# Seven block products in place of eight in the down projection of an MLP, with its weights prepared two and three stages earlier

## The diff under test

`mlp_down` takes two by two blocks (two quarter chunks, two column halves, two pairs of tiles) and makes seven block products of sums in place of eight (FOURS = 32 rounds of 7 x 2 x 2 x 3 = 84 products; the 17th tile stays with plain products, 30 per chunk). Each round's sums and halves of the hidden operands are made on VectorE and ScalarE, and 14 results of 512 columns are added to the residual. The four sums of `w_down`'s blocks and the halves of all seven operands come from DRAM (`scr["wd"]`), written in 32 pieces earlier: 15 in the gates' stage (one per tile) and 17 in the query projection (one per two groups). For each piece GpSimd's DMA queue loads 512 KB and stores 1792 KB; VectorE makes four sums of 256 columns and a lower half of 1792, ScalarE an upper half of 1792. There are two buffers for loaded pieces and one for the halves.

```diff
 # query_projection (the gates' stage has the same helpers, one piece per tile)
+            @block.gpsimd
+            def _(pool):
+                def load_blocks(n):
+                    if n >= 2:
+                        pool.wait_ge(dlo_ok, n - 1)
+                    else:
+                        pool.wait_ge(wlo_ok, KD)
+                    lower, upper = down_blocks(io, PIECES[n])
+                    pool.dma_start(block_of[n % 2][:, 0:8:7], lower).then_inc(d_in[n % 2], 16)
+                    pool.dma_start(block_of[n % 2][:, 3:6:2], upper).then_inc(d_in[n % 2], 16)
+
+                def store_operands(n):
+                    pool.wait_ge(dlo_ok, n + 1)
+                    pool.dma_start(down_operands(scr, PIECES[n]), halves.bitcast(F32).rearrange("p l s n -> p (l s) n")).then_inc(d_st, 16)
+
+                load_blocks(0)
+                load_blocks(1)
+                for n in range(len(PIECES)):
+                    store_operands(n)
+                    if n + 2 < len(PIECES):
+                        load_blocks(n + 2)
 # ScalarE
+                def down_half(n):
+                    act.wait_ge(dsum_ok, 4 * n + 4)
+                    if n:
+                        act.wait_ge(d_st, 16 * n)
+                    nc.scalar.activation(halves[:, 0], block_of[n % 2][:, 0:7], ACT.Copy).then_inc(dhi_ok, 1)
                         nc.scalar.activation(st[:, n % 4, 0:wide], acc[:, n % 4, 0:wide], ACT.Copy).then_inc(q_ok, 1)
                         if (t := prepared_after(b, m)) is not None:
                             upper_half(t)
+                        if n % 2 and 0 <= n // 2 - 3:
+                            down_half(n // 2 - 3)
 # VectorE
+                def down_sums(n):
+                    o = [block_of[n % 2][:, i] for i in range(8)]
+                    dve.wait_ge(d_in[n % 2], 32 * (n // 2 + 1))
+                    nc.vector.tensor_tensor(o[2], o[7], o[0], ALU.subtract).then_inc(dsum_ok, 1)
...
+                def down_half(n):
+                    dve.wait_ge(dhi_ok, n + 1)
+                    nc.vector.tensor_tensor(halves[:, 1], block_of[n % 2][:, 0:7], halves[:, 0].bitcast(F32), ALU.subtract).then_inc(dlo_ok, 1)
-                for t in range(BT, TILES):
-                    lower_half(t)
+                for b in range(BLOCKS):
+                    for m in range(KD):
+                        n = b * KD + m
+                        if (t := prepared_after(b, m)) is not None:
+                            lower_half(t)
+                        if n % 2 and 0 <= n // 2 - 2 < len(PIECES):
+                            down_sums(n // 2 - 2)
+                        if n % 2 and 0 <= n // 2 - 3:
+                            down_half(n // 2 - 3)
 # mlp_down, the weights and the products
+                def load_weights(q, i):
                     if q:
+                        sp.wait_ge(mm, product(2 * q - 1, ORDER.index(i), 1))
+                    sp.dma_start(w[:, :, i].rearrange("p l f n -> p l (f n)").bitcast(F32),
+                                 scr["wd"][q % CHUNKS][:, :, i].rearrange("p l f n -> p l (f n)")).then_inc(w_in[i], 16)
...
+                def four(d):
+                    q = chunk(d)
+                    for s, i in enumerate(ORDER):
+                        pe.wait_ge(w_in[i], 16 * (q + 1))
+                        pe.wait_ge(alo_ok, 4 * d + i // 2 + 1)
+                        for x in range(2):
+                            if s in (2, 4, 5, 6):
+                                pe.wait_ge(sum_ok, product(d, {2: 0, 4: 2, 5: 1, 6: 4}[s], x))
+                            elif d:
+                                pe.wait_ge(sum_ok, product(d - 1, {0: 6, 1: 5, 3: 3}[s], x))
+                            for f in range(2):
+                                cols = slice((2 * f + x) * P, (2 * f + x + 1) * P)
+                                ins = product3(nc, acc[:, x, PLACE[s]], a[:, d % 2, 0, i, cols], a[:, d % 2, 1, i, cols],
+                                               w[:, 0, i, f], w[:, 1, i, f], s in (0, 1, 3) and f == 0, f == 1, s not in (0, 1, 3))
+                            ins.then_inc(mm, 1)
```

More of the change, by code:

```diff
@@ L83, in product3, with down_blocks, down_operands @@
     return nc.tensor.matmul(out, w_lo, x_hi, start=False, stop=last, skip_group_check=onto)
+def down_blocks(io, n):
+    q, f, half = n // 4, n // 2 % 2, n % 2
+    rows = io["w_down"][0].rearrange("(c k f p) (a b n) -> c f b k p a n", c=8, k=2, p=P, a=2, b=2)[q, f, half]
+    return rows[0], rows[1]
+def down_operands(scr, n):
+    q, f, half = n // 4, n // 2 % 2, n % 2
+    return scr["wd"][q].rearrange("p l i f n -> p (l i) f n")[:, :, f, 256 * half:256 * half + 256]
 def identity_matrix(nc, pool, ident, filled, done):
@@ L1241, in gate_and_output_projection @@
         glu_raw = x[:].rearrange("p a (k n) -> p (a k) n", k=2)
+        PIECES = range(0, 15)
+        flat = raw[:].rearrange("p k n -> p (k n)")
+        block_of = [flat[:, 2048 * i:2048 * i + 2048].rearrange("p (s n) -> p s n", s=8) for i in range(2)]
+        halves = flat[:, 4096:4096 + 3584].bitcast(F32R).rearrange("p (l s n) -> p l s n", l=2, s=7)
+        d_in, dsum_ok, dhi_ok, dlo_ok, d_st = [sem(f"d_in{i}") for i in range(2)], sem("dsum"), sem("dhi"), sem("dlo"), sem("d_st")
         glu_ps = ps("glu", [P, 2, 512])
@@ L1527, in query_projection @@
         mm, q_ok, q_st = sem("mm"), sem("q"), [sem(f"q_st{i}") for i in range(4)]
+        PIECES = range(15, 32)
+        flat = raw[:].rearrange("p k n -> p (k n)")
+        block_of = [flat[:, 2048 * i:2048 * i + 2048].rearrange("p (s n) -> p s n", s=8) for i in range(2)]
+        halves = flat[:, 4096:4096 + 3584].bitcast(F32R).rearrange("p (l s n) -> p l s n", l=2, s=7)
+        d_in, dsum_ok, dhi_ok, dlo_ok, d_st = [sem(f"d_in{i}") for i in range(2)], sem("dsum"), sem("dhi"), sem("dlo"), sem("d_st")
         SIZES = (4, 4, 3, 3, 3)
@@ L1571, in _, with load_blocks, store_operands, down_half @@
                     sp.wait_ge(q_st[i], BLOCKS * KD // 4 * 16)
+            @block.gpsimd
+            def _(pool):
+                def load_blocks(n):
+                    if n >= 2:
+                        pool.wait_ge(dlo_ok, n - 1)
+                    else:
+                        pool.wait_ge(wlo_ok, KD)
+                    lower, upper = down_blocks(io, PIECES[n])
+                    pool.dma_start(block_of[n % 2][:, 0:8:7], lower).then_inc(d_in[n % 2], 16)
+                    pool.dma_start(block_of[n % 2][:, 3:6:2], upper).then_inc(d_in[n % 2], 16)
+                def store_operands(n):
+                    pool.wait_ge(dlo_ok, n + 1)
+                    pool.dma_start(down_operands(scr, PIECES[n]), halves.bitcast(F32).rearrange("p l s n -> p (l s) n")).then_inc(d_st, 16)
+                load_blocks(0)
+                load_blocks(1)
+                for n in range(len(PIECES)):
+                    store_operands(n)
+                    if n + 2 < len(PIECES):
+                        load_blocks(n + 2)
+                pool.wait_ge(d_st, 16 * len(PIECES))
             @block.scalar
             def _(act):
+                def down_half(n):
+                    act.wait_ge(dsum_ok, 4 * n + 4)
+                    if n:
+                        act.wait_ge(d_st, 16 * n)
+                    nc.scalar.activation(halves[:, 0], block_of[n % 2][:, 0:7], ACT.Copy).then_inc(dhi_ok, 1)
                 def upper_half(t):
@@ L2520, in mlp_down @@
         sb, ps = room.sb, room.ps
+        w = sb("w", [P, 2, 7, 2, 512], F32R)
+        a = sb("a", [P, 2, 2, 7, 512], F32R)
+        one = sb("one", [P, 2, 2, 2, P], F32R)
         g_last = sb("g_last", [P, D])
@@ L2525, in mlp_down @@
         xs = sb("xs", [P, XT, D])
[L2526 to L2530, removed]
+        raw = sb("raw", [P, 2, 7, 512])
+        raw_one = sb("raw_one", [P, 2, 2, P])
+        acc = ps("acc", [P, 2, 3, 512])
+        one_ps = ps("one", [P, 2, 512])
@@ L2536, in mlp_down @@
+        mm, sum_ok, one_mm, one_ok = sem("mm"), sem("sum"), sem("one_mm"), sem("one")
         sumsq, var, rstd, y_ok = sem("sumsq"), sem("var"), sem("rstd"), sem("y")
[L2538 to L2571, removed]
+        FOURS = 2 * CHUNKS * 2
@@ new lines, in mlp_down, with pair, slot @@
+        product = lambda d, s, x: 14 * d + 2 * s + x + 1
+        chunk = lambda d: d // 2
+        finishing = lambda d: 0 <= d < FOURS and chunk(d) % CHUNKS == CHUNKS - 1
+        def pair(d, x):
+            return 4 * (d // (2 * CHUNKS)) + 2 * (d % 2) + x
+        def slot(d, x, e):
+            return 2 * (pair(d, x) % 4) + e
+        DONE = [2 * p + e for p in range(4) for e in range(2)] + [TILES - 1] + [2 * p + e for p in range(4, 8) for e in range(2)]
+        turn = lambda block: DONE.index(block)
@@ L2600, in load_rows @@
[L2600 to L2629, removed]
@@ L2630, in _ @@
-                sp.dma_start(g_last[:], io["g_final"].partition_broadcast(P)).then_inc(gl_in, 16)
[L2631 to L2641, removed]
```

(193 more changed lines are left out.)

157 lines of the change are left out of this document (74 added, 83 removed).

## What the kernel has to compute

```python
x = x + concat(pool_mixer, s5_mixer) @ w_out        # the gates' stage
x = x + cross_attn(rmsnorm(x), mk, mv, w_q, w_o)    # begins with the query projection
hm = rmsnorm(x, g_mlp)
x = x + jnp.square(jax.nn.relu(hm @ w_up)) @ w_down
y = rmsnorm(x, g_final)
```

## Where the time went without the edit

| | before |
|---|---|
| median of 3 runs | 2887.8 us |
| the profiled execution: its time, its span | 2884.86 us, 2882.9 us |
| TensorE matmul busy, share of the span | 2660.2 us, 92% |
| VectorE busy, ScalarE busy | 1430.6 us (50%), 988.2 us (34%) |
| GpSimd busy | 91.3 us (3%) |
| DMA, mean over the span | 156 GB/s |
| DMA queue of GpSimd (q0), whole kernel | 4736 packets, 13.11 MB |
| gates' stage, 560 to 740 us: tiles normed (line 1437) | 13 |
| same, 570 to 610 us: VectorE, ScalarE busy | 12.65, 11.64 of 40 us |
| same: DMA share and rate | 0.35, 117 GB/s |
| query projection, 840 to 880 us: VectorE, ScalarE busy | 3.68, 7.32 of 40 us |
| same: DMA share and rate | 0.29, 88 GB/s |
| down stage, 2160 to 2860 us: VectorE, ScalarE busy | 310.97, 136.41 of 700 us |
| same: DMA share and rate | 0.34, 102 GB/s |

### One profiled run, no edit

The page is one execution under the profiler, slowest core; times in us unless marked ns, Lnnn a source line. Parts: engine busy times, 40 slices in busy tenths (PEclk is TensorE's granted clock), DMA queues, the critical chain, the costliest instruction groups (busy, mean ns, idle before and its releaser), DMA issues. The chain is left out here.

```text
span 2882.9 us, 36142 instructions
## 1 busy us (share of the span) xinstructions
PE 2660.2 (92%) x14103; PEld 2335.9 (81%) x14103; DVE 1430.6 (50%) x2271; ACT 988.2 (34%) x1812; POOL 91.3 (3%) x197
## 2 busy tenths in 40 slices
PE   7998896999799698799589999999989999999998
PEld 7986564888589687588589999999978888888887
DVE  5873463332311265256466666667744444544444
ACT  4231223332321254334355655556632121221111
POOL 0003000000000000000000000000000000000001
PEclk9999997999899799899799999999999999999999
DMA  5445986343532544467764383474363323623322
GB/s 161 124 140 146 250 206 203 103 140 132 200 106 65 195 148 160 153 241 293 281 221 130 121 284 121 139 244 144 128 233 103 102 89 102 212 84 92 95 81 66
DMA packets 374628, 449.48 MB, mean 156 GB/s; under 512 B 83773, under 2 KB 315517, under 8 KB 371964
## 3 DMA queue, kind: packets, MB, share of 16 engines
q1 hardware_dynamic: 349708, 424.85, 45.9%
q0 software_dynamic: 4736, 13.11, 1.5%
q10 hardware_dynamic: 20016, 9.21, 1.1%
HBM read 295.16 MB, written 151.94 MB: 155 GB/s over the span
## 5 line engine op out<-in xcount | busy, mean ns | idle before, releaser
L81 PE MATMUL s_ps_acc<-s_ops,s_w_hi 128*128 128x384 f32 (+1 forms) x1344 | 440.9, 328 | 38.5 <-DMA s_ops<-scr_h 27.8
L82 PE MATMUL s_ps_acc<-s_ops,s_w_hi 128*128 128x384 f32 (+1 forms) x1344 | 440.2, 328 | 0.0
L83 PE MATMUL s_ps_acc<-s_ops,s_w_lo 128*128 128x384 f32 (+1 forms) x1344 | 440.1, 327 | 0.0
L81 PE MATMUL s_ps_acc<-s_w_hi,s_a_hi 128*128 128x512 f32 x1088 | 424.2, 390 | 13.3 <-DVE s_w_lo L2695 11.3
L82 PE MATMUL s_ps_acc<-s_w_lo,s_a_hi 128*128 128x512 f32 x1088 | 424.0, 390 | 0.0
L83 PE MATMUL s_ps_acc<-s_w_hi,s_a_lo 128*128 128x512 f32 x1088 | 423.9, 390 | 0.0
L2710 DVE TENSOR_TENSOR s_xs<-s_xs,s_ps_acc 128x1024 f32<-128x1024 f32 x136 | 165.9, 1221 | 388.4 <-PE s_ps_acc L83 388.4
L81 PEld LDWEIGHTS s_ps_acc<-s_ops,s_w_hi 128*128 128x128 f32 x1344 | 254.4, 189 | 40.0 <-DMA s_ops<-scr_h 28.6
L82 PEld LDWEIGHTS s_ps_acc<-s_ops,s_w_hi 128*128 128x128 f32 x1344 | 254.4, 189 | 0.0
L83 PEld LDWEIGHTS s_ps_acc<-s_ops,s_w_lo 128*128 128x128 f32 x1344 | 254.2, 189 | 0.0
L81 PEld LDWEIGHTS s_ps_acc<-s_w_hi,s_a_hi 128*128 128x128 f32 x1088 | 204.8, 188 | 56.3 <-issue 13.9
(11 more groups left out here) (347 smaller groups left out, 4483.2 us busy)
## 6 DMA issues: line engine op xcount, KB each, us to landing
s_raw<-in_w_up_dram SPq DMA_DIRECT2D x96, 512.0 KB, 5.0
s_a<-scr_a SPq DMA_DIRECT2D x64, 512.0 KB, 5.0
s_raw<-in_w_down_dram SPq DMA_DIRECT2D x64, 512.0 KB, 3.7
scr_h<-s_hs SPq DMA_DIRECT2D x17, 1792.0 KB, 7.7
scr_a<-s_c SPq DMA_DIRECT2D x32, 768.0 KB, 4.4
s_ops<-scr_h SPq DMA_DIRECT2D x28, 768.0 KB, 10.4
s_x<-in_x_prompt_dram SPq DMA_DIRECT2D x32, 512.0 KB, 4.6
scr_a<-s_c SPq DMA_DIRECT2D x16, 640.0 KB, 3.7
```

The source lines that it names most:

```text
L81: nc.tensor.matmul(out, w_hi, x_hi, start=first, stop=False, skip_group_check=onto)
L82: nc.tensor.matmul(out, w_hi, x_lo, start=False, stop=False, skip_group_check=onto)
L83: return nc.tensor.matmul(out, w_lo, x_hi, start=False, stop=last, skip_group_check=onto)
```

## Measured

Run time went up by 3.6%.

| | before | after |
|---|---|---|
| median of 4 runs each | 2885.99 us (2879.49 to 2890.31) | 2987.61 us (2985.77 to 2991.02) |
| ratio, 95% interval | | 1.0355 (1.0333 to 1.0378) |
| span of the profiled execution | 2882.9 us | 2986.0 us |
| VectorE busy | 1430.6 us | 1740.4 us |
| last tile normed in the gates' stage | 756.2 us | 785.7 us |

The change is slower by 101.6 us, and the marks say where. The two stages that prepare the weights lose 130.0 us (971.9 to 1101.9), some 30 to 33 in the gates' stage and 97 in the query projection. From the attention to the start of the down stage nothing is lost or won (130.0 late at the keys, 128.3 at the MLP's first product, 130.0 at the down stage's first product). The down stage gives back 27 us (2986.0 - 2882.9 = 103.1, in place of 130.0).

The account below looks back on a forecast made before the run. It took TensorE to bound the down stage and a store-and-load loop to bound the query projection: 2888 - 53 (down stage) + 83 (query projection) + 8 (gates' stage), about 2925 us, with 2845 to 2985 us holding it 8 times in 10.

Parts of the forecast that it names:

- A step of 13.5 us in the query projection, 83 us lost: Query projection: store, load, four sums and a lower half close a loop; 16 steps x 13.5 us against 133 us.
- 9 to 10: Query projection: us for a 1792 KB store (7.7 us) and the 512 KB load behind it (3.7 us alone) together.
- The 133 us that the sum sets against the turns: Query projection: the time set against 16 steps x 13.5 us, giving about 83 us lost.
- 8.6 us for two groups: Query projection before the change: 40 groups in 167 us, so 8.6 us for two.
- 8 us in the gates' stage, because the loop nearly fits the tile: Gates' stage: a tile takes about 13.8 us, so the loop nearly fits; 8 us allowed as loss.
- 53 us gained in the down stage: Down stage: 73 us of products saved, some 20 us given back, about 53 us gained.
- the 20 us to be given back: Down stage: loss from close VectorE work, few result banks and norms at group ends, start and tail included; some 20 us.
- VectorE, forecast near its limit: Down stage: VectorE needs some 16.5 us per round against 18.3 us of products.
- The first product at 2155.84 us: Down stage before the change: 3264 products run from 2155.84 to 2868.74 us, 0.218 us each.
- The 73 us that 336 products were said to be worth: Down stage: 336 products fewer x 0.218 us, 73 us gone if TensorE stays fed.
- The strongest way to the other side: Query projection: loads and stores overlap until a step fits 8.6 us; kernel near 2835 us; faster by over 0.2% at 0.31.

## Looking back

### Why the change was slower, and where the prediction went wrong

**The main cause.** A piece of w_down passes through a closed loop: GpSimd's queue stores the halves and loads the next piece behind that store, VectorE makes the sums, ScalarE and VectorE the halves, and only then do the buffers come free for the next store and load. In the query projection one turn took 14.3 us on average, where the products of two column groups, to which it is tied, take 9.0 us. VectorE and ScalarE waited in program order for the transfers (152 and 168 us), held up operands and result banks, and TensorE followed. With a third buffer for the pieces and a second one for the halves, all work and traffic unchanged, a turn took 9.0 us and the whole kernel 2899.65 us in place of 2987.61: 88 us less. In the gates' stage the same loop cost 26 us: with the store reading from a tensor outside the loop and the loads issued ahead of it the kernel took 2961.54 us. The two make 114 of the 130 us that these stages lost; the down stage's gain of some 27 us brings the 130 down to the 101.6 us that the kernel is slower.

**Faster or slower.** The prediction held that the preparation would cost more than the seven products give back, by this loop: right, and shown by those two runs. It forecast 2925 us with 2845 to 2985 as range; the time came out 2.6 us above the range. The mechanism was right, and three terms of the sum were too kind, by some 65 us together.

- *A step of 13.5 us in the query projection, 83 us lost.* Measured 97 us, of which the loop cost 86 and a tail that the sum leaves out 11. Sixteen turns took 229.4 us, not 216. In a steady turn of 14.0 us, 10.2 pass from the store's issue to the first sum, which the sum put at 9 to 10: the store took 8.8 us to land, not the 7.7 read from a store of the same size that SyncE issues, and GpSimd was occupied 2.5 us with issuing a store and two loads. Another 0.3 us pass from the end of the lower half to the next issue. The 133 us that the sum sets against the turns are wrong as well: they do not follow from its own 8.6 us for two groups (16 x 8.6 is 138), and the same sixteen pairs of groups took 143.4 us before. By luck this slip raised the forecast loss by 10 us and hid most of the 13 us by which the turns were under-sized. The tail: the attention waits for the store of the last piece, and even with the deeper buffers it begins 18.8 us after the last copy of results, before the change 7.8.
- *8 us in the gates' stage, because the loop nearly fits the tile.* Measured 30 to 33 us. The step that failed is comparing the loop with the mean tile of 13.8 us. The tiles before were long and short by turns, then 12.1 us each, and even the loop's quickest turns there, 14.0 us, do not fit those: the late tiles took mostly 13.8 to 14.8 us. Earlier, turns in which VectorE waited for a load (9 of 15 pieces in the whole stage, 36.7 us) alternate with turns in which the tile's own work stood in front of the piece, for here the loop is threaded through the norm and the residual of each tile in program order; four of the long tiles grew by 4 to 7 us, and the mean turn was 15.9 us. That threading is read from the trace and was not tested by itself. A loop that about equals the mean step did not fit.
- *53 us gained in the down stage.* Measured 26.5 us, with the down stage changed alone (2857.53 us against 2884.07). The count was right: 336 products fewer, and a triple of them every 0.68 us as before. What was too small is the 20 us to be given back, start and tail included: it was some 50. The products span 711 us where 2928 of them at 178 per 40 us need 658, so some 53 us are lost in stalls, where the kernel before lost some 10 (743.5 us against 733); and the tail is 6 us longer, with four tiles to norm at the end in place of one. The loss is not where the prediction saw the pressure: VectorE, forecast near its limit, is 82% busy in the steady part and costs TensorE nothing. It lies at the ends: 86 products missing in the first 40 us, 80 at the change of the tile group, 7 to 8 per 40 us for the 17th tile's turns. The first is an order of loads: with the second round's hidden operands loaded ahead of 4 MB of weights the kernel took 2976.27 us, 11 us less. The other two were not tried; there the trace shows VectorE waiting for residual rows (6.6 us at 2627) and TensorE for the 17th tile's operands.
- *The first product at 2155.84 us.* That is the first row of the down stage in the profile's chain of waits, which lists only its longest pieces; it is not the first product of the stage. By tile the products of before begin at 2130.0, so one takes (2873.5 - 2130.0) / 3264 = 0.228 us, not 0.218. The 73 us that 336 products were said to be worth should have been 77; by luck this misreading brought the forecast nearer to the measured time.

**The strongest way to the other side** was named as loads and stores overlapping until a step fits 8.6 us. With more buffers in the query projection that does happen (a step of 9.0 us, which is the products' own pace), but only because the buffers allow it, and it ends at 2899.65 us, still 0.6% slower than before: gates' stage, tail and a down stage at half its gain leave nothing over.

**The landing times.** On GpSimd's queue the 1792 KB stores landed in 8.8 us (median). The 256 KB loads landed in 2.9 us at the shortest and in 8.4 to 8.5 us (median) behind a store; issued ahead of the store, in the run with the gates' loop taken away, in 3.9 and 4.3 us (medians of the two loads of a piece). The Trainium skill, page "DMA: Bandwidth & Descriptors", section "Anatomy of one DMA — SWDGE (gpsimd) path", fits a transfer on this queue by 2.0 us + bytes / 436 GB/s, an estimate from that page of 6.2 us for the store and 2.6 us for a load: the trace comes near it for the load and not for the store. Its section "Queues, rings and completion order" says, of the queues of SyncE and ScalarE, that on each DMA engine descriptors are consumed in ring order; on GpSimd's queue the 8.4 us behind a store and the 3.9 us ahead of it agree with such an order.

### What to carry to other kernels

Work put into an engine's idle share is free only if its own loop (transfer in, work, transfer out, buffer free) is shorter than the step of the stage that hosts it; add up that loop with issue times and landings, not the engines' busy shares, and treat a loop equal to the mean step as too long. Where two kinds of buffers close such a loop, deepen both: one alone moved the step from 14.3 to 13.1 or 14.1 us, both to 9.0. And in a queue that works in order, what the in-order engine asks for first belongs first, ahead of megabytes that are needed later.

### What the runs showed of the hardware that was not expected

The DMA engines carried 329 to 335 GB/s at a share of about 1 for 80 us beside products that lost nothing (the 40 copies span 167.2 us with and without the traffic), and 390 GB/s in one window of 40 us in which 1 MB loads of weights ran. After a pause of 13 us at the start of the down stage the products of the changed kernel start 0.43 us apart, from the third product until 2265.3 us, and from then on 0.23 us apart. The granted clock is 0.50 from 2260.0 to 2265.3 us, the lower of TensorE's two levels (1.2 GHz), and 0.94 from there to 2268.0, nearly all at the upper (2.4 GHz). With a dozen products at the slower pace, this pause cost about 2.5 us more than its own length.
